# A hybrid attention layer on eight cores: a fourth place for the keys' rows, the sparse heads' exponentials in two parts, and two sets of transposes moved

## The chip, the cores and the metric

The kernel runs on all eight cores of one Trainium2 chip. Each core computes 128 of the 1024 output rows, and the cores don't talk to each other. The metric is the device time of the slowest core, in microseconds, median over runs.

## The reference, cut to what matters

```python
def reference(x, mem, ...):                      # x (1, 1024, 2048), mem (1, 256, 2048), float32
    hn = rms_norm(x, g_norm)
    aq, ak, av, bq, bk, bv, iq, ik, iw, cq, gate = split(hn @ w_in)
    oa = sliding_window_sink_attention(aq, ak, av, sinks, rel_bias)   # 16 heads of 64, own chunk and two before
    ob = indexed_sparse_attention(bq, bk, bv, iq, ik, iw, rel_bias)   # 4 heads of 128, the 256 best keys by an index score
    mk, mv = split(rms_norm(mem, g_mem) @ w_mem_kv)
    oc = memory_cross_attention(cq, mk, mv)                           # 4 heads of 128 over 256 memory rows
    y = concatenate([oa, ob, oc]) * silu(gate)
    return rms_norm(x + y @ w_out, g_final)
```

All arithmetic is float32. The kernel gets it from TensorE by splitting each operand into a high part (fp32r) and a low part, and by three products: high by high, high by low, low by high.

## The kernel before, in words

A core owns chunks `core` and `15 - core` of 64 rows. Its work is one list of 208 entries, PLAN (`plan`, L76), and every engine's program is a loop over that list with `if n == ..._AT` for what lies beside the entries. So the order on each engine is written out by hand, and the engines meet through semaphores that only count up. An engine takes its instructions strictly in program order: what stands behind a waiting instruction waits too.

The entries, in order: Q 0 to 15, the first projections of the core's own rows; IK 0 to 15, the index keys (one per 128 rows of x transposed, that is, of the model dimension), between them q k (the sparse queries times the keys' weights, from a tile wk of 256 KB) and S k (sparse logits over all keys); O 0 to 55, the own rows' remaining projections; MK and MV 0 to 15, the memory's keys and values; T and U and V, the output projection with the sparse heads' values between.

Weight tiles w (512 KB) go through five raw places (w_raw). ScalarE (ACT) copies a tile to its high part w_hi (`high`, L785), VectorE (DVE) or GpSimd subtracts for the low part w_lo (`low`, L1105, L728), TensorE (PE) waits for it (`split_ready`, L1495). `split_step` says beside which entry a tile is split. SyncE (SP) asks for every load in one queue, in the list's order (L601, L619, L631, L693), and waits before each until its place is free.

*Keys' rows.* x transposed comes in 16 tiles of 512 KB through x_raw (L488), NX = 3 places. For tile k ACT writes hn_hi (`x_high`, L777) and the square (`x_square`, L783), DVE writes hn_lo (`x_low`, L1096) and adds the square (`x_add`, L1103). SP asks for tile k once tile k - 3 has its low part and its square (`x_tile`, L627). Tiles 0 to 3 are asked for at IK 0, tile i + 3 at IK i, and the tile wk of q k at q k, in the same queue. W (4 KB per partition) holds the index scores from the first of them on; before that it isn't used. q k ends in bank 5; ACT and DVE copy it out as q_hi and q_lo, and q k + 1 waits for q_lo.

*Sliding heads.* At KZ_AT (O 52) PE turns the keys' rows kst into banks 4 to 6, ACT and DVE copy them out as kz_hi and kz_lo. At AQ_AT (O 54) PE waits for kz_lo and turns aq into banks 5 and 6; ACT and DVE copy out aqT and the two side halves (s.aqT_low counts them). At MK 0 come the first logits (L1802). At CQ_AT (MV 0) PE waits for cq (copied by ACT) and for aqT_low and turns cq into bank 6; DVE copies it to cqT. At MV 1 PE turns the first pair's probabilities SA into bank 6 too, and so waits for cqT. Two entries later they are multiplied with the values into bank 7.

*Sparse heads.* At T 5 DVE makes the logits SB of the second pair of heads, the maxima bm and, per free slot, the picked ones nv (s.b_pick). At B_EXP_AT (T 7) ACT runs ten exponentials in place, five for each pair hp, each with a sum. At T 9 DVE makes the reciprocals. From T 10 on PE turns SB two slots at a time (`B_P_AT`), ACT and DVE copy out PTB_hi (L1039, L1043) and PTB_lo (L1433), and U 0 waits for all nine slots.

Of the kernel before, what the change touches and what calls it, by code (L numbers as in the profile page):

```python
# [110 lines left out]

NRAW, NW, NX, NXW, NRING, NMT = 5, 4, 3, 4, 12, 4
NSQ = 4
# [82 lines left out]
CQ_AT = M0 + 1  # L196
KZ_AT, AQ_AT = AT["O", 52], AT["O", 54]
SCORE_AT = [AT["q", S_EARLY + 1], AT["S", S_EARLY], AT["q", S_EARLY + 2], AT["S", S_EARLY + 1]]
# [28 lines left out]
QUERY_AFTER_MEM = 15  # L227
B_EXP_AT, B_SUM_AT = B_S_AT[1] + 2, B_S_AT[1] + 4
B_Y_AT = AT["T", len(T_A) + len(T_C) - 1]
# [177 lines left out]
def hybrid_layer(nc, xT, xwT, x_rows, x_own, memT, mem_rows, gains, w_stream, sinks, rel_bias, one_hot, picks_in, free_in, g_final,  # L407
# [3 lines left out]
    with ctx:  # L411
# [75 lines left out]
        B = take(12 * KB)  # L487
        x_raw = at("x_raw", [P, NX, SEQ], F32, B)  # L488
        rstd_w = at("rstd_w", [P, NB, P], F32, B)
# [77 lines left out]
        def loaded(t):  # L567
# [6 lines left out]
            return s.w_loaded[SPLITS[t] % NRAW], 16 * (SPLITS[t] // NRAW + 1)  # L574

        def ring_of(t):
            return RING[t] % NW
# [11 lines left out]
        def _(sp):  # L589
# [37 lines left out]
            def x_tile(k):  # L627
                if k >= NX:
                    sp.wait_ge(s.x_low, k - NX + 1)
                    sp.wait_ge(s.xsq_done, k - NX + 1)  # L630
                sp.dma_start(x_raw[:, k % NX, :], xT[k]).then_inc(s.x_loaded[k % NX], 16)  # L631

# [120 lines left out]
        def _(act):  # L753
# [12 lines left out]
            def x_high(k):  # L766
# [8 lines left out]
                if k >= NRING:  # L775
                    act.wait_ge(s.w_used, AT["S", k - NRING] + 1)
                act.activation(hn_hi[:, k % NRING, :], x_raw[:, k % NX, :], ACT.Copy, scale=gT[:, k:k + 1]).then_inc(s.x_high, 1)  # L777

            def x_square(k):
                if k >= 3:  # L780
                    act.wait_ge(s.xsq_added, k - 2)
                dst = xsq_sum[:, :] if k == 0 else xsq[:, k % 2, :]
                act.activation(dst, x_raw[:, k % NX, :], ACT.Square).then_inc(s.xsq_done, 1)  # L783

# [53 lines left out]
            for n, (kind, i) in enumerate(PLAN):  # L838
# [182 lines left out]
                if n == T0:  # L1021
                    act.wait_ge(s.w_used, T0)
                    for t in range(2):
                        act.activation(mv[:, t, :], bank[2 + t], ACT.Copy, scale=mrstd[:, t:t + 1]).then_inc(s.mv_ready, 1)
                if n == B_EXP_AT:
                    act.wait_ge(s.b_pick, 4)
                    for hp in range(2):
                        for g, (a, z) in enumerate(GROUPS):
# [45 lines left out]
        def _(dve):  # L1074
# [17 lines left out]
            def x_low(k):  # L1092
                dve.wait_ge(s.x_high, k + 1)
                if k == 6:
                    dve.wait_ge(s.line_stored, 16 * LINE_STORES)
                dve.scalar_tensor_tensor(out=hn_lo[:, k % NRING, :], in0=x_raw[:, k % NX, :], scalar=gT[:, k:k + 1],  # L1096
                                         in1=hn_hi[:, k % NRING, :].bitcast(F32), op0=ALU.mult, op1=ALU.subtract).then_inc(s.x_low, 1)
# [138 lines left out]
            for n, (kind, i) in enumerate(PLAN):  # L1236
# [92 lines left out]
                if n == CQ_AT:  # L1329
                    dve.wait_ge(s.cq_turned, 1)  # L1330
                    dve.tensor_copy(cqT[:, :, :].rearrange("p a b -> p (a b)"), bank[6]).then_inc(s.cqT_ready, 1)
                for j in range(PAIRS):
# [152 lines left out]
        def _(pe):  # L1485
# [188 lines left out]
            def beside(n):  # L1674
# [59 lines left out]
                if n == CQ_AT:  # L1734
                    pe.wait_ge(s.own_evac, 4)
                    pe.wait_ge(s.aqT_low, 2)
                    turn(bank[6], [cq[:, P * b:P * b + P] for b in range(4)], s.cq_turned)
                for j in range(PAIRS):
# [8 lines left out]
                for j in range(PAIRS):  # L1747
                    if n == A_V_AT[j]:
                        pe.wait_ge(s.a_copied, j + 1)
                        if j == 0:  # L1750
                            pe.wait_ge(s.own_evac, 4)
                        else:
                            pe.wait_ge(s.y_low, j)
# [17 lines left out]
                for j in range(PAIRS):  # L1771
                    if n == A_T_AT[j]:
                        pe.wait_ge(s.a_probs, j + 1)
                        if j == 0:
                            pe.wait_ge(s.cqT_ready, 1)
                        else:
# [245 lines left out]
```

## Time and profile before

| | |
|---|---|
| median of 3 runs | 457.17 us (456.47 to 457.62) |
| profiled execution, its own time | 461.01 us |
| its span, slowest core (core 7) | 459.2 us |
| spans of the other cores | 446.7 to 454.1 us |
| PE busy | 416.5 us, 91% of the span |
| DVE busy | 332.4 us, 72% |
| ACT busy | 284.4 us, 62% |
| DMA | 106.07 MB, 231 GB/s on average |
| granted clock of PE, core 7 | 0.973 of full |

The span runs from the first to the last instruction of a core in one profiled execution. Busy times of an engine add up its instructions without waits. The weight loads of PE (PEld) run beside its matmuls. A line like L1096 is a line of the kernel; where a helper holds the instruction, the line is the helper's.

### The profile page before, as it was taken

To read this page: it belongs to the slowest core of one execution; us is meant where nothing else is said; L and a number is where in the kernel's file an instruction comes from. 1 tells how busy PE (TensorE), PEld (TensorE's weight loads), DVE (VectorE), ACT (ScalarE), POOL (GpSimd) and SP (SyncE) were. 2 spreads that over 40 slices of the span, in tenths; PEclk is the share of its full clock that TensorE was granted. 3 is DMA by queue.
4 is the path that set the end of the run, shared out by engine and by line. 5 is a ranking of instruction groups with operands and counts; after the bars stand their busy time and mean duration, and the time that the engine had idled before them with its cause. 6 is when DMAs were issued, how large, how long until landed. Compare 5 with 4: busy or idle time off the path is not lost. (4 is left out here: it accounts for less than half of the span.)

```text
span 459.2 us, 7013 instructions; the slowest of 8 cores (446.7 to 459.2 us)
## 1 busy us (share of the span) xinstructions
PE 416.5 (91%) x2536; PEld 360.2 (78%) x2536; DVE 332.4 (72%) x656; ACT 284.4 (62%) x439; POOL 88.9 (19%) x44
## 2 busy tenths in 40 slices
PE   5999668998969989998988799999997999999992
PEld 5798547996757878886876598998886899999971
DVE  3899898956438978999879878755787854443484
ACT  6797888845217576586579586654678744333363
POOL 0000000000006868876763000004000000000000
PEclk8899979999998999999999999999998999999998
DMA  8999467859786998889888994562675899633942
GB/s 212 301 308 304 144 213 228 261 138 238 148 268 158 290 324 295 269 244 304 239 299 221 264 390 160 169 190 95 211 247 190 233 297 375 190 136 96 360 142 91
DMA packets 39492, 106.07 MB, mean 231 GB/s; under 512 B 5090, under 2 KB 14578, under 8 KB 39458
## 3 DMA queue, kind: packets, MB, share of 16 engines
q1 hardware_dynamic: 38258, 102.92, 72.9%
q10 hardware_dynamic: 1200, 2.70, 2.5%
q8 instruction: 20, 0.33, 0.3%
q14 instruction: 14, 0.11, 0.1%
HBM read 103.85 MB, written 3.39 MB: 234 GB/s over the span
## 5 line engine op out<-in xcount | busy, mean ns | idle before, releaser
L793 ACT ACTIVATE w_hi<-w_raw 128x1024 fp32r<-128x1024 f32 (+1 forms) x136 | 143.2, 1058 | 100.8 <-PE bank L1492 57.3
L1112 DVE TENSOR_TENSOR w_lo<-w_raw,w_hi 128x1024 fp32r<-128x1024 f32 (+1 forms) x104 | 135.3, 1305 | 81.0 <-ACT w_hi L793 80.8
L732 POOL TENSOR_TENSOR w_lo<-w_raw,w_hi 128x1024 fp32r<-128x1024 f32 x32 | 76.9, 2420 | 161.9 <-DVE w_lo L1112 151.9
L1488 PE MATMUL bank<-w_hi,own_hi 128*128 128x512 f32 (+1 forms) x160 | 54.7, 391 | 8.7 <-DVE w_lo L1112 4.9
L1492 PE MATMUL bank<-w_hi,own_lo 128*128 128x512 f32 (+1 forms) x160 | 52.6, 377 | 0.0
L1490 PE MATMUL bank<-w_lo,own_hi 128*128 128x512 f32 (+1 forms) x160 | 52.5, 377 | 0.0
L1488 PEld LDWEIGHTS bank<-w_hi,own_hi 128*128 128x128 f32 x160 | 29.6, 193 | 18.5 <-issue 5.9
L1488 PE MATMUL bank<-q_hi,hn_hi 128*128 128x256 f32 (+2 forms) x128 | 40.5, 316 | 0.0
L1165 DVE TENSOR_SCALAR_CACHE_REDUCE count_junk<-W,cand 128x1024 bf16<-128x1024 f32 x31 | 39.5, 1273 | 0.5
L1490 PE MATMUL bank<-q_lo,hn_hi 128*128 128x256 f32 (+2 forms) x128 | 38.6, 301 | 0.0
L1492 PE MATMUL bank<-q_hi,hn_lo 128*128 128x256 f32 (+2 forms) x128 | 38.5, 301 | 0.0
L1488 PE MATMUL bank<-PTB_hi,w_hi 128*128 128x256 f32 (+1 forms) x128 | 38.0, 297 | 0.0
L1490 PE MATMUL bank<-PTB_lo,w_hi 128*128 128x256 f32 (+1 forms) x128 | 38.0, 297 | 0.0
L1492 PE MATMUL bank<-PTB_hi,w_lo 128*128 128x256 f32 (+1 forms) x128 | 37.8, 295 | 0.0
L1490 PEld LDWEIGHTS bank<-w_lo,own_hi 128*128 128x128 f32 x160 | 30.8, 193 | 5.7
L1492 PEld LDWEIGHTS bank<-w_hi,own_lo 128*128 128x128 f32 x160 | 30.8, 193 | 5.6
L1488 PE MATMUL bank<-w_hi,yT_hi 128*128 128x512 f32 x64 | 27.4, 428 | 1.8 <-DVE w_lo L1112 1.5
L1488 PEld LDWEIGHTS bank<-q_hi,hn_hi 128*128 128x128 f32 x128 | 25.0, 196 | 1.3 <-DVE q_lo L1203 0.5
L1490 PEld LDWEIGHTS bank<-q_lo,hn_hi 128*128 128x128 f32 x128 | 25.0, 195 | 1.3 <-issue 0.5
L1492 PE MATMUL bank<-w_hi,yT_lo 128*128 128x512 f32 x64 | 25.5, 399 | 0.0
L1492 PEld LDWEIGHTS bank<-q_hi,hn_lo 128*128 128x128 f32 x128 | 24.9, 195 | 0.7
L1490 PE MATMUL bank<-w_lo,yT_hi 128*128 128x512 f32 x64 | 25.4, 397 | 0.0
(262 smaller groups left out, 903.5 us busy)
## 6 DMA issues: line engine op xcount, KB each, us to landing
w_raw<-w_stream SPq DMA_DIRECT2D x105, 512.0 KB, 6.0
w_raw<-w_stream SPq DMA_DIRECT2D x16, 514.0 KB, 8.2
x_raw<-x_turned SPq DMA_DIRECT2D x16, 512.0 KB, 5.0
w_raw<-x_rows SPq DMA_DIRECT2D x16, 512.0 KB, 6.4
wk_raw<-w_stream SPq DMA_DIRECT2D x16, 256.0 KB, 5.6
xw_raw<-x_near_turned SPq DMA_DIRECT2D x16, 192.0 KB, 7.0
xn_raw<-mem_rows ACTq DMA_DIRECT2D x4, 512.0 KB, 8.0
memT_raw<-mem_turned SPq DMA_DIRECT2D x16, 128.0 KB, 7.3
```

The costliest lines, as they stand in the source:

```text
L732: pool.tensor_tensor(w_lo[:, ring_of(t), 0:w], raw_of(t, 0, w), w_hi[:, ring_of(t), 0:w].bitcast(F32), ALU.subtract)\
L793: act.activation(w_hi[:, ring_of(t), 0:w], raw_of(t, 0, w), ACT.Copy).then_inc(s.w_high, 1)
L1112: dve.tensor_tensor(dst, raw, hi.bitcast(F32), ALU.subtract).then_inc(s.w_low_dve, 1)
L1165: dve.tensor_scalar(count_junk[:, :], W[:, :], now.bitcast(F32), 0.0, ALU.is_ge, ALU.add, accum_out=count).then_inc(s.narrowed, 1)
L1488: pe.matmul(d, hi, r, start=start, stop=False)
L1490: pe.matmul(d, hi, r, start=False, stop=False)
L1492: last = pe.matmul(d, lo, r, start=False, stop=stop)
```

## The change

The keys' rows get a fourth place, and the fourth is W. The exponentials of the first pair of sparse heads move from entry T 7 to T 6, those of the second pair from T 7 to T 8. The turning of kst and its copies move from O 52 to O 51, that of aq from O 54 to O 53, on all three engines. cq is still turned beside MV 0, but into bank 7; the first turning of probabilities waits for aqT_low in place of cqT, and the first product with the values waits for cqT in place of cq's copy.

```diff
--- before.py
+++ after.py
@@ -109,7 +109,7 @@
 AT = {entry: n for n, entry in enumerate(PLAN)}
 ENTRIES = len(PLAN)
 
-NRAW, NW, NX, NXW, NRING, NMT = 5, 4, 3, 4, 12, 4
+NRAW, NW, NX, NXW, NRING, NMT = 5, 4, 4, 4, 12, 4
 NSQ = 4
 WARM = 10
 WW = 1032
@@ -194,7 +194,7 @@
 B_S_AT = [T0 + 2, T0 + 5]
 B_P_AT = [T0 + 10, T0 + 11, T0 + 12, T0 + 13, T0 + 14]
 CQ_AT = M0 + 1
-KZ_AT, AQ_AT = AT["O", 52], AT["O", 54]
+KZ_AT, AQ_AT = AT["O", 51], AT["O", 53]
 SCORE_AT = [AT["q", S_EARLY + 1], AT["S", S_EARLY], AT["q", S_EARLY + 2], AT["S", S_EARLY + 1]]
 SUMS_AT = AT["q", S_INDEX]
 TURN_AT = [AT["O", 0], AT["O", 1]]
@@ -225,7 +225,7 @@
 ST_AT = AT["O", GROUP_END[-1]]
 ST_ACT = (4, 5, 8)
 QUERY_AFTER_MEM = 15
-B_EXP_AT, B_SUM_AT = B_S_AT[1] + 2, B_S_AT[1] + 4
+B_EXP_AT, B_SUM_AT = [B_S_AT[1] + 1, B_S_AT[1] + 3], B_S_AT[1] + 4
 B_Y_AT = AT["T", len(T_A) + len(T_C) - 1]
 U_PLACES = ((0, 1, 2, 3), (4, 5, 6, 7))
 LINE_AT = [AT["Q", 4], AT["Q", 12]]
@@ -485,7 +485,7 @@
         cqT = at("cqT", [P, CH, P], F32, A + 4 * KB)
 
         B = take(12 * KB)
-        x_raw = at("x_raw", [P, NX, SEQ], F32, B)
+        x_three = at("x_three", [P, NX - 1, SEQ], F32, B)
         rstd_w = at("rstd_w", [P, NB, P], F32, B)
         relu_s = at("relu_s", [P, 2, SEQ], F32, B + 4 * KB)
         gsc = at("gsc", [P, 2 * 1024], F32, B)
@@ -572,6 +572,10 @@
             if KIND[t] == "V":
                 return s.n_loaded[i % 2], 16 * (KT // 2 + i // 2 + 1)
             return s.w_loaded[SPLITS[t] % NRAW], 16 * (SPLITS[t] // NRAW + 1)
+
+        def x_raw(k):
+
+            return W[:, :] if k % NX == NX - 1 else x_three[:, k % NX, :]
 
         def ring_of(t):
             return RING[t] % NW
@@ -628,7 +632,7 @@
                 if k >= NX:
                     sp.wait_ge(s.x_low, k - NX + 1)
                     sp.wait_ge(s.xsq_done, k - NX + 1)
-                sp.dma_start(x_raw[:, k % NX, :], xT[k]).then_inc(s.x_loaded[k % NX], 16)
+                sp.dma_start(x_raw(k), xT[k]).then_inc(s.x_loaded[k % NX], 16)
 
             def along_line(first, *steps):
                 return bass.AP(line_dram.tensor, line_dram.offset + first, [list(step) for step in steps])
@@ -774,13 +778,13 @@
                     act.wait_ge(s.iq_turned, 1)
                 if k >= NRING:
                     act.wait_ge(s.w_used, AT["S", k - NRING] + 1)
-                act.activation(hn_hi[:, k % NRING, :], x_raw[:, k % NX, :], ACT.Copy, scale=gT[:, k:k + 1]).then_inc(s.x_high, 1)
+                act.activation(hn_hi[:, k % NRING, :], x_raw(k), ACT.Copy, scale=gT[:, k:k + 1]).then_inc(s.x_high, 1)
 
             def x_square(k):
                 if k >= 3:
                     act.wait_ge(s.xsq_added, k - 2)
                 dst = xsq_sum[:, :] if k == 0 else xsq[:, k % 2, :]
-                act.activation(dst, x_raw[:, k % NX, :], ACT.Square).then_inc(s.xsq_done, 1)
+                act.activation(dst, x_raw(k), ACT.Square).then_inc(s.xsq_done, 1)
 
             def high(t):
                 act.wait_ge(*loaded(t))
@@ -1022,9 +1026,9 @@
                     act.wait_ge(s.w_used, T0)
                     for t in range(2):
                         act.activation(mv[:, t, :], bank[2 + t], ACT.Copy, scale=mrstd[:, t:t + 1]).then_inc(s.mv_ready, 1)
-                if n == B_EXP_AT:
-                    act.wait_ge(s.b_pick, 4)
-                    for hp in range(2):
+                for hp in range(2):
+                    if n == B_EXP_AT[hp]:
+                        act.wait_ge(s.b_pick, 4)
                         for g, (a, z) in enumerate(GROUPS):
                             v = SB[:, hp, a:z]
                             bias = bn[:, 2 * g + hp:2 * g + hp + 1] if g < 2 else nv[:, hp, g - 2:g - 1]
@@ -1093,7 +1097,7 @@
                 dve.wait_ge(s.x_high, k + 1)
                 if k == 6:
                     dve.wait_ge(s.line_stored, 16 * LINE_STORES)
-                dve.scalar_tensor_tensor(out=hn_lo[:, k % NRING, :], in0=x_raw[:, k % NX, :], scalar=gT[:, k:k + 1],
+                dve.scalar_tensor_tensor(out=hn_lo[:, k % NRING, :], in0=x_raw(k), scalar=gT[:, k:k + 1],
                                          in1=hn_hi[:, k % NRING, :].bitcast(F32), op0=ALU.mult, op1=ALU.subtract).then_inc(s.x_low, 1)
 
             def x_add(k):
@@ -1328,7 +1332,7 @@
                         last.then_inc(s.aqT_low, 1)
                 if n == CQ_AT:
                     dve.wait_ge(s.cq_turned, 1)
-                    dve.tensor_copy(cqT[:, :, :].rearrange("p a b -> p (a b)"), bank[6]).then_inc(s.cqT_ready, 1)
+                    dve.tensor_copy(cqT[:, :, :].rearrange("p a b -> p (a b)"), bank[7]).then_inc(s.cqT_ready, 1)
                 for j in range(PAIRS):
                     if n == A_Y_AT[j]:
                         y_low(j, turned_at(j))
@@ -1734,7 +1738,7 @@
                 if n == CQ_AT:
                     pe.wait_ge(s.own_evac, 4)
                     pe.wait_ge(s.aqT_low, 2)
-                    turn(bank[6], [cq[:, P * b:P * b + P] for b in range(4)], s.cq_turned)
+                    turn(bank[7], [cq[:, P * b:P * b + P] for b in range(4)], s.cq_turned)
                 for j in range(PAIRS):
                     if n == A_Y_AT[j]:
                         y_turn([j])
@@ -1748,7 +1752,7 @@
                     if n == A_V_AT[j]:
                         pe.wait_ge(s.a_copied, j + 1)
                         if j == 0:
-                            pe.wait_ge(s.own_evac, 4)
+                            pe.wait_ge(s.cqT_ready, 1)
                         else:
                             pe.wait_ge(s.y_low, j)
                         v = slice(P + CHUNK * (j // 4), P + CHUNK * (j // 4) + CHUNK)
@@ -1772,7 +1776,7 @@
                     if n == A_T_AT[j]:
                         pe.wait_ge(s.a_probs, j + 1)
                         if j == 0:
-                            pe.wait_ge(s.cqT_ready, 1)
+                            pe.wait_ge(s.aqT_low, 2)
                         else:
                             pe.wait_ge(s.a_copied, j)
                         turn(bank[6], [SA[:, j % 2, e, P * b:P * b + P] for e in range(2) for b in range(2)], s.a_turned)
```

## Rows read from the trace of the kernel before

**Rows 1.** The cores' spans and granted clocks.

```profile
core 4: 446.7 us, clock 0.973
...
core 7: 459.2 us, clock 0.973
```

**Rows 2.** Waits of SP's queue, 38 to 80 us: total, times, longest.

```profile
SPq L630 <- ACT xsq_sum L783: 11.9, 1, 11.9
```

**Rows 3.** Timeline of SP: start, us, what it issued (58 to 61, 64 to 72 us).

```profile
60.64 0.33 SPq L631 DMA_DIRECT2D x_raw<-x_turned  x1
...
65.49 0.43 SPq L601 DMA_DIRECT2D wk_raw<-w_stream  x1
...
70.75 0.43 SPq L601 DMA_DIRECT2D wk_raw<-w_stream  x1
```

**Rows 4.** Timeline of PE, keys' stage: start, us, what [idle before, releaser].

```profile
70.18 1.16 PE L1561 MATMUL bank<-bqT,wk_raw 128*128 128x128 f32 x8 [1.46 <-DMA wk_raw<-w_stream]
...
76.92 1.16 PE L1561 MATMUL bank<-bqT,wk_raw 128*128 128x128 f32 x8 [0.51 <-DMA wk_raw<-w_stream]
...
82.96 1.05 PE L1561 MATMUL bank<-bqT,wk_raw 128*128 128x128 f32 x8
```

**Rows 5.** Timeline of DVE, keys' stage.

```profile
66.71 1.28 DVE L1096 SCALAR_TENSOR_TENSOR hn_lo<-x_raw,gT,hn_hi 128x1024 fp32r<-128x1024 f32 x1
...
73.73 0.69 DVE L1203 TENSOR_TENSOR q_lo<-bank,q_hi 128x512 fp32r<-128x512 f32 x1
...
80.27 0.69 DVE L1203 TENSOR_TENSOR q_lo<-bank,q_hi 128x512 fp32r<-128x512 f32 x1
...
85.53 0.69 DVE L1203 TENSOR_TENSOR q_lo<-bank,q_hi 128x512 fp32r<-128x512 f32 x1
```

**Rows 6.** Timeline of PE on core 1, then on core 5, at q 2.

```profile
77.94 1.16 PE L1561 MATMUL bank<-bqT,wk_raw 128*128 128x128 f32 x8 [1.87 <-DMA wk_raw<-w_stream]
...
77.94 1.16 PE L1561 MATMUL bank<-bqT,wk_raw 128*128 128x128 f32 x8 [0.18 <-DMA wk_raw<-w_stream]
```

**Rows 7.** Timeline of PE, around the memory keys.

```profile
249.43 1.09 PE L1506 MATMUL bank<-ident,aq 128*128 128x128 f32 x8 [1.70 <-DVE kz_lo L1318]
...
254.71 0.35 PE L1488 MATMUL bank<-kz_hi,aqT_hi 128*128 128x256 f32 x1 [1.38 <-DVE side_lo L1326]
...
257.68 0.66 PE L1506 MATMUL bank<-ident,cq 128*128 128x128 f32 x4 [0.24 <-ACT cq L937]
...
262.96 0.63 PE L1506 MATMUL bank<-ident,SA 128*128 128x128 f32 x4 [1.82 <-DVE cqT L1331]
```

**Rows 8.** Timeline of ACT, the same stretch.

```profile
259.50 1.06 ACT L793 ACTIVATE w_hi<-w_raw 128x1024 fp32r<-128x1024 f32 x1 [1.88 <-DMA w_raw<-w_stream]
...
261.76 0.19 ACT L1010 ACTIVATION_READ_ACCUMULATOR SA<-SA,neg 128x1 f32 x1
```

**Rows 9.** Timeline of SP, the same stretch.

```profile
248.30 0.69 SPq L619 DMA_DIRECT2D w_raw<-w_stream  x1
```

**Rows 10.** Instructions of L1032 and L1417: ns min/median/max, first and last start.

```profile
L1032 ACT ACTIVATION_READ_ACCUMULATOR SB<-SB,nv x6: 187/187/188, 343.1 to 346.2; 128x1 f32 x6
...
L1417 DVE SCALAR_TENSOR_TENSOR nv<-picks,bn,nv x2: 221/222/224, 339.9 to 340.0; 128x3 f32<-128x3 f32 x2
```

**Rows 11.** Timeline of DVE behind the exponentials.

```profile
347.36 1.22 DVE L1112 TENSOR_TENSOR w_lo<-w_raw,w_hi 128x1024 fp32r<-128x1024 f32 x1 [3.99 <-ACT w_hi L793]
```

**Rows 12.** Timeline of PE at T 10.

```profile
346.43 0.66 PE L1506 MATMUL bank<-ident,SB 128*128 128x128 f32 x4 [0.90 <-ACT SB L1032]
...
348.64 0.51 PE L1488 MATMUL bank<-w_hi,yT_hi 128*128 128x512 f32 x1 [1.54 <-DVE w_lo L1112]
```

**Rows 13.** Busy us by stretch: PE, PEld, DVE, ACT, POOL, clock, DMA, GB/s.

```profile
350.00:353.00 3.00, 3.00 (x16) 2.81 (x14) 2.93 (x9) 1.07 (x2) 0.00 (x0) 0.52 0.75 213
```

**Rows 14.** Timeline of PE on core 0, the first U.

```profile
351.30 0.47 PE L1488 MATMUL bank<-PTB_hi,w_hi 128*128 128x512 f32 x1 [0.65 <-DVE PTB_lo L1433]
```

**Rows 15.** Timeline of PE at q 9.

```profile
136.99 1.35 PE L1561 MATMUL bank<-bqT,wk_raw 128*128 128x128 f32 x8 [3.75 <-DMA wk_raw<-w_stream]
```

## The prediction

> **What bounds it now.** I first read the spans of the cores [rows 1]: the time is the slowest core's, here core 7. The profiled execution took 461.0 us for a span of 459.2, so 1.8 us lie around it. TensorE (PE) works nearly throughout, so in the timeline of PE I looked for the few places where it stands idle, asked for each what ended the wait, and then what would end it next. The change touches three.
>
> *Keys' stage (50 to 97 us).* The rows of x come through three places, and SyncE (SP) asks for them and for the keys' weights wk in one order. SP's waits show it held 11.9 us at x tile 3, until ScalarE (ACT) has squared tile 0 [rows 2]. Every later x tile holds it in the same way, and the wk tiles stand behind them: wk 1 was asked for only at 65.49 and wk 2 at 70.75 [rows 3], and PE stood 1.46 us for wk 1 and 0.51 us for wk 2 [rows 4]. From there to 105 us PE has no such wait.
>
> *Around the memory keys (243 to 263 us).* PE stood 1.70 us ahead of the turning of aq (for kz_lo), 1.38 us ahead of the first sliding logits (for side_lo), 0.24 us ahead of the turning of cq and 1.82 us ahead of the turning of the first probabilities (for cqT) [rows 7].
>
> *Sparse heads' exponentials (341 to 361 us).* Ten exponentials, each with a read of the accumulator, hold ACT until 346.2 + 0.19 = 346.4 [rows 10]. The tile of w behind them comes late: VectorE (DVE) stood 3.99 us for it [rows 11]. PE stood 0.90 us for the exponentials and 1.54 us for w_lo [rows 12]. From 350 to 353 its clock was 0.52 of full, so nearly all the time at the lower of its two levels (1.2 against 2.4 GHz) [rows 13].
>
> **Part by part.** *Fourth x place.* No compute instruction and no DMA is added. SP now waits for tile k-4 in place of k-3, so tile 3 goes out right behind tile 2 and each later one a step sooner. Tile 7 will wait for x_low(3), which let tile 6 go at 60.64, an issue of 0.33 us [rows 3]; so wk 1 goes out at 61.0, not 65.49. How long a load takes: wk 2 was asked for at 70.75 and used at 76.92, so 6.2 us [rows 3, 4]. Wk 1 is there by 67.2; PE would be free for it at 70.18 - 1.46 = 68.72. That wait goes whole. Ahead of wk 2 stands tile 9, which will wait for x_low(5), done at 66.71 + 1.28 = 68.0 [rows 5]; so wk 2 goes out at 68.4 and is there by 74.6. PE, now 1.5 us early, wants it at 74.9. It also wants q_lo(1): 73.73 + 0.69 = 74.4 [rows 5], just in time. Gain on core 7: 1.46 + 0.51 = **2.0 us**. Late next would be DVE: one group (two x tiles, one q_lo) takes it 85.53 - 80.27 = 5.3 us [rows 5], and PE 82.96 - 76.92 = 6.0 us [rows 4]; so PE keeps the lead. The line's stores are in SP's order too, but wait only for a line that was ready long before. Tile 3 (512 KB) now loads beside the end of the first stage, where it could hold up a w tile by its own length, at most the 6.2 us of such a load shared with the others in flight, say a quarter, 1.5 us, and at least by nothing. It is issued behind them, so I take nothing. And the gain is kept: the next loads (wk 8, the first w tiles, the table builds) wait for PE's progress, so they shift with it. Other cores: PE's wait for wk 2 alone was 1.87 us on core 1 and 0.18 us on core 5 [rows 6], so the gain lies between 0.2 and some 2.4 us (both wk tiles). As the slowest core is what is timed, and slow ones have the long waits, I charge a usual run with 1.75.
>
> *cq turned into bank 7; the first turn of probabilities waits for aqT_low.* The same four transposes and one copy. The wait for cqT, 1.82 us, goes. Late next are the probabilities: ACT's last read of that pair is 261.76 + 0.19 [rows 8], so the turning starts at 262.0, not 262.96: **0.95 us**. They sit on ACT behind the w tile that landed at 259.50 after a wait of 1.88 us [rows 8], so nothing in this stage starts them sooner. cqT is now wanted first by the A product four us further on: hidden.
>
> *kz and aq turned sooner* (O 52 to 51, O 54 to 53: 12 and 8 transposes, 3 and 6 copies on ACT, 3 and 6 subtractions on DVE, no DMA). ACT gets to the kz copies one w split (1.06 us) sooner, and kz_lo, done at 249.4, comes near 247.8. PE, with one entry less ahead of it, stands some 1.7 us again, but turns aq 1.6 us sooner; the memory keys start 1.3 us sooner. Then PE wants cq, whose copy stands on ACT behind another w tile: 257.68 again [rows 7]. So on core 7 it is worth nothing; on a core whose tile landed sooner up to 1.3 us, stopped again by the probabilities. What is late: the w tile for O 54 is split 1.4 us later, so SP asks some 0.7 us later for the one that lands at 259.50. That was asked for at 248.30 [rows 9] and took 11.2 us, five more than wk 2, so it lay in a queue, and 0.7 us is covered; uncovered it costs 0.7. Bounds of the stage: +0.2 to +1.8 us. I take 0.95, and 0.9 for a usual run.
>
> *Exponentials in two parts.* The same ten. Part one goes to entry T 6 and waits there for the picks, 339.9 + 0.22 and a second of the pair: 340.25 [rows 10]. Queued behind it on ACT: the w tile for T 9 (before, split ahead of the exponentials), the copy of PT, the tile for T 10. ACT will do: part one (half of 4.8 us) to 342.6, tile 9 to 343.6, PT to 344.1, tile 10 to 345.1, two yT copies, part two to 347.8, tile 11 to 348.8. DVE has tile 9 at 344.8, where PE wants it at 343.9: a stall of 0.9 us. T 9 ends at 346.2, and PE waits for part two until 347.8: 1.6 us. So 2.5 us of stalls in place of 0.90 + 1.54 = 2.44 [rows 12]. DVE gets tile 11 at 348.8; before, it took it up at 348.9, behind the tile of 347.36 [rows 11]. From there DVE is the bound: on core 0 PE waited 0.65 us at the first U for the last PTB_lo [rows 14]. So what PE wins is taken back: between -0.3 and +0.3 us; I take **0.1**.
> The rows also show what the low clock costs: 3 us at half speed [rows 13] is 1.5 us of PE's work, 1.7 with its edges. If one stall of 2.4 us becomes two apart, the clock may stay up. The Trainium skill (TensorE: Matmul & The Clock Gate, What's actually happening) says that idleness lowers the clock and steady work raises it again; by it, with PE the bound, the sum would be 1.7 us lower. Core 0's wait for DVE speaks against that.
>
> **Sum.** 461.0 - 2.0 - 0.95 - 0.1 = 458.0 for an execution like the profiled one, which stood 3.8 us above the median of the three runs, 457.17. A usual run: 457.17 - 1.75 - 0.9 - 0.1 = **454.4 us**. About 0.3%, 1.4 us, is what a measurement of this kernel can tell from no change.
>
> **Rivals.**
> (a) *Something takes the keys' stage back.* q_lo(1) is only 0.5 us early; if DVE leads, or the w tiles after 100 us land when they did, 0.9 + 0.1 us stay: 456.2. Against: DVE's group is 5.3 us to PE's 6.0. Chance 0.14.
> (b) *The split of the exponentials costs.* The low clock begins at the first of the two stalls and lasts over both, another 3 us at half speed: 454.4 + 1.5 = 455.9. For: ACT's order puts two w tiles behind part one. Against: DVE has 3.99 us of slack there [rows 11]. Chance 0.10.
> (c) *The clock stays up and DVE is not the bound*: 454.4 - 1.7 = 452.7. Chance 0.08.
> (d) *Slower: the table builds and first w tiles, 103 to 138 us.* Core 7 stood 3.75 us there for wk 9 [rows 15], core 4 did not, and core 4 ended 12.5 us sooner [rows 1]. If the cores reach this stretch more nearly together and the slowest has that wait a second time and 0.7 us more, it is 454.4 + 4.4 = 458.8. It decides once the added wait passes 2.8 + 1.4 = 4.2 us. The Trainium skill (HBM Reference, Specifications) has the two cores of a pair share one memory's bandwidth, which would be its mechanism. Chance 0.05.
> (e) *The change does not do what it says*: another wait holds SP ahead of wk: 457.2, 0.05. SP's waits name only the squares and x_low.
>
> **Numbers.** Forecast 0.58 (own range 453.2 to 455.7). Faster by over 0.3%: forecast, (c) and a little of (b), 0.68. Within: (a), (e), most of (b), 0.27. Slower: 0.05. The range 452.6 to 457.0 takes in forecast, (a), (b), (c) and the bounds of the unknown costs.
>
> **What would show it.** Right: SP not held at tile 3; wk 1 asked for near 61; PE's waits for wk 1 and wk 2 gone, first scores 2 us sooner; in place of the wait for cqT one for SA, 0.9 us shorter; PE's wait for the copy of cq grown on the slowest core; two stalls around the exponentials of some 2.5 us in sum, and the first U as far behind entry T 6 as before. Wrong: a new wait of PE on q_lo or hn_lo at 70 to 80 us; w tiles landing later against PE's progress; part two over 1.6 us behind T 9, or the first U sooner or later by over 0.5 us.

## The result, and the profile after

The changed kernel took 467.43 us (median of 4 runs, 465.76 to 469.25), the kernel before 457.39 (4 runs, 456.47 to 457.99): a ratio of 1.0235, 95% interval 1.0183 to 1.0287. The forecast was 454.4 us in a range of 452.6 to 457.0, so it missed by 13 us, and no rival reached this far. Experiments on four other chips, below, find what made it slow in the kernel before as often as in the changed one; the first chip was not measured again. For reading all times that follow, one thing is needed: in some executions, of every kernel here, the two cores of a pair (0 and 1, 2 and 3, and so on) show a granted clock of 0.81 for some 160 us and end some 12 us later, and the comparison keeps such executions where both dies have them.

The spans and granted clocks of the cores in the profiled execution after (its own time is 469.25 us):

```profile
core 0: 466.1 us, clock 0.911
...
core 3: 458.8 us, clock 0.914
...
core 7: 467.5 us, clock 0.906
```

Before, no core was under 0.973 [rows 1]. All eight cores have the lower mean here, so it is not one core's accident. Where in time it lies, the busy times by stretch show. Core 7 after (columns: stretch and length, PE, PEld, DVE, ACT, POOL, each with its instructions, then granted clock, DMA share, GB/s):

```profile
67.00:72.00 5.00, 5.00 (x34) 4.53 (x33) 5.00 (x5) 5.00 (x6) 0.00 (x0) 1.00 0.68 221
72.00:112.00 40.00, 39.13 (x225) 34.94 (x224) 27.74 (x27) 22.59 (x27) 0.00 (x0) 0.81 0.66 199
112.00:152.00 40.00, 39.96 (x188) 32.46 (x187) 25.77 (x49) 18.95 (x23) 9.92 (x4) 0.79 0.75 205
152.00:192.00 40.00, 40.00 (x199) 35.32 (x199) 31.41 (x80) 23.27 (x28) 29.92 (x13) 0.81 0.78 267
192.00:232.00 40.00, 40.00 (x195) 34.75 (x194) 33.69 (x90) 23.93 (x30) 27.44 (x12) 0.81 0.83 247
232.00:262.00 30.00, 27.42 (x145) 22.25 (x144) 24.79 (x50) 23.85 (x36) 14.27 (x7) 1.00 0.96 271
```

Core 7 before, the same stretches:

```profile
72.00:112.00 40.00, 37.94 (x243) 32.83 (x241) 28.69 (x29) 24.80 (x28) 0.00 (x0) 1.00 0.78 220
112.00:152.00 40.00, 35.14 (x190) 28.53 (x189) 24.15 (x48) 15.96 (x20) 9.92 (x4) 0.96 0.81 195
152.00:192.00 40.00, 38.65 (x221) 33.36 (x220) 34.65 (x89) 25.52 (x31) 32.75 (x15) 1.00 0.89 288
192.00:232.00 40.00, 37.93 (x189) 30.70 (x188) 35.04 (x89) 25.50 (x31) 28.35 (x12) 1.00 0.94 279
```

From 72 to 232 us the clock is 0.81 after and (but for one short dip) 1.00 before. PE is busier after (159.1 of 160 us against 149.7) and does less (807 matmuls against 843). That is how a slower engine looks in this view: more busy time for fewer instructions, with the waits eaten up. The matmuls show it as well. At 150 us two 128x512 products of w_hi or w_lo take 0.69 to 0.70 us after, and the next two start 0.52 us behind them,

```profile
149.95 0.69 PE L1496 MATMUL bank<-w_hi,own_lo 128*128 128x512 f32 x2
150.47 0.70 PE L1492 MATMUL bank<-w_hi,own_hi 128*128 128x512 f32 x2
```

and before 0.62 to 0.63 us, with starts 0.47 us apart:

```profile
150.17 0.63 PE L1490 MATMUL bank<-w_lo,own_hi 128*128 128x512 f32 x2
150.64 0.62 PE L1492 MATMUL bank<-w_hi,own_lo 128*128 128x512 f32 x2
```

The Trainium skill (TensorE: Matmul & The Clock Gate, Seeing it yourself) has such a third level: a current limit takes a whole die to 13/16 once three of its cores run dense matmuls, and holds it while the load lasts. The level agrees (0.81). The rest does not: all eight cores run dense matmuls in every execution here, and the runs below show the level in about a third of the pairs of cores, mostly in one pair of a die and not in the other, and it ends while PE goes on at 91% busy (27.42 of 30 us above).

**The steps themselves** came out nearly as forecast, and this can be seen beside the clock. Core 7 after, SP's timeline in the keys' stage:

```profile
60.80 0.36 SPq L635 DMA_DIRECT2D W<-x_turned  x1
61.21 0.42 SPq L605 DMA_DIRECT2D wk_raw<-w_stream  x1
65.26 3.25 SPq L635 DMA_DIRECT2D x_three<-x_turned  x2
68.57 0.42 SPq L605 DMA_DIRECT2D wk_raw<-w_stream  x1
```

Wk 1 goes out at 61.21 and wk 2 at 68.57 (forecast 61.0 and 68.4; before 65.49 and 70.75 [rows 3]). PE's timeline in that stage no longer has a wait there (compare [rows 4]):

```profile
68.89 1.05 PE L1565 MATMUL bank<-bqT,wk_raw 128*128 128x128 f32 x8
...
75.21 1.24 PE L1565 MATMUL bank<-bqT,wk_raw 128*128 128x128 f32 x8
```

PE's timeline around the memory keys, where [rows 7] had 1.70, 1.38, 0.24 and 1.82 us, and then at T 9, T 10 and the first U:

```profile
254.16 1.09 PE L1510 MATMUL bank<-ident,aq 128*128 128x128 f32 x8 [1.38 <-DVE kz_lo L1322]
...
265.34 1.12 PE L1510 MATMUL bank<-ident,cq 128*128 128x128 f32 x4 [3.04 <-ACT cq L941]
...
353.43 0.51 PE L1492 MATMUL bank<-w_hi,yT_hi 128*128 128x512 f32 x1 [0.86 <-DVE w_lo L1116]
356.27 0.66 PE L1510 MATMUL bank<-ident,SB 128*128 128x128 f32 x4 [1.19 <-ACT SB L1036]
...
369.57 0.47 PE L1492 MATMUL bank<-PTB_hi,w_hi 128*128 128x512 f32 x1 [0.65 <-DVE PTB_lo L1437]
```

The waits for side_lo and for cqT are gone and the wait for cq has grown, as forecast; the wait for SA that the forecast put in place of cqT's isn't there on this core. Around the exponentials two stalls stand in place of one pair (0.86 and 1.19 us; forecast 0.9 and 1.6), and the first U waits for DVE (0.65 us, on this core not there before).

### The profile page after: what moved, and what is told of

Same layout as the page of the kernel before. It is cut to its first block and busy times, and to the rows that moved or that the text cites. A ratio compares the mean times of both kernels' runs of the same rounds, so it can differ in the third digit from the quotient of the medians.

```text
span 467.5 us, 7012 instructions; the slowest of 8 cores (458.8 to 467.5 us)
## 1 busy us (share of the span) xinstructions
PE 435.2 (93%) x2536; PEld 378.8 (81%) x2536; DVE 331.6 (71%) x656; ACT 284.7 (61%) x439; POOL 88.8 (19%) x44
## 5 line engine op out<-in xcount | busy, mean ns | idle before, releaser
L1492 PE MATMUL bank<-w_hi,own_hi 128*128 128x512 f32 (+1 forms) x160 | 57.4, 410 | 6.2 <-DVE w_lo L1116 5.9
L1494 PE MATMUL bank<-w_lo,own_hi 128*128 128x512 f32 (+1 forms) x160 | 55.3, 397 | 0.0
L1496 PE MATMUL bank<-w_hi,own_lo 128*128 128x512 f32 (+1 forms) x160 | 55.3, 396 | 0.0
L1492 PEld LDWEIGHTS bank<-w_hi,own_hi 128*128 128x128 f32 x160 | 32.3, 209 | 14.3 <-issue 5.9
L1496 PEld LDWEIGHTS bank<-w_hi,own_lo 128*128 128x128 f32 x160 | 33.4, 209 | 5.8
L1494 PEld LDWEIGHTS bank<-w_lo,own_hi 128*128 128x128 f32 x160 | 33.5, 209 | 5.6
L1492 PEld LDWEIGHTS bank<-q_hi,hn_hi 128*128 128x128 f32 x128 | 27.8, 217 | 1.3 <-issue 0.3
L1494 PEld LDWEIGHTS bank<-q_lo,hn_hi 128*128 128x128 f32 x128 | 27.7, 217 | 1.4 <-issue 0.6
L1496 PEld LDWEIGHTS bank<-q_hi,hn_lo 128*128 128x128 f32 x128 | 27.7, 217 | 0.7
L1492 PEld LDWEIGHTS bank<-PTB_hi,w_hi 128*128 128x128 f32 x128 | 24.1, 188 | 2.0 <-DVE w_lo L1116 1.1
```

The source lines that it names most:

```text
L1492: pe.matmul(d, hi, r, start=start, stop=False)
L1494: pe.matmul(d, hi, r, start=False, stop=False)
L1496: last = pe.matmul(d, lo, r, start=False, stop=stop)
```

## The experiments

Each was timed beside the kernel before on its own chip: the first four kernels on one chip, the next four on a second, then three, then one. Because the 0.81 level hits single pairs, I read each kernel in two ways: how many pairs have it (a mean clock of either core under 0.95), and the mean span of the cores that don't. The errors given are standard errors with cores taken as independent, so they are rough.

| kernel | executions, of them with a pair at 0.81 | pairs at 0.81 | mean span of the other cores, us |
|---|---|---|---|
| before (four chips) | 55, 45 | 78 of 220 | 451.6 ± 0.2 |
| whole change (c, e, l) | 30, 19 | 32 of 120 | 449.0 ± 0.3 |
| whole change, first comparison | 4, 4 | 10 of 16 | 448.4 ± 1.0 |
| a_place | 6, 4 | 10 of 24 | 451.0 ± 0.9 |
| b_rest | 6, 4 | 8 of 24 | 450.0 ± 0.7 |
| d_oldwait | 6, 5 | 7 of 24 | 451.4 ± 0.7 |
| f_zeros | 8, 4 | 9 of 32 | 446.4 ± 0.5 |
| g_exp_together | 6, 3 | 5 of 24 | 449.0 ± 0.6 |
| h_turns_late | 8, 8 | 12 of 32 | 449.2 ± 0.5 |
| j_cq_only | 4, 3 | 6 of 16 | 450.1 ± 0.7 |
| k_cq_first | 6, 5 | 9 of 24 | 448.4 ± 0.6 |

The three stages were also read from PE's timeline on the profiled cores at full clock. The cores reach a stage up to 16 us apart, so each stage is taken between two instructions of its own: the keys' stage from the first q 0 product to the first `ikT,iqT`, the memory keys from the start of O 50 to the first turning of SA, the exponentials from the last turning of SA ahead of them to the first U. The table has PE's waits in each, and how long it lasts, as means in us:

| kernel (cores) | waits for wk | keys' stage lasts | waits, memory keys | memory keys last | waits, exponentials | exponentials last |
|---|---|---|---|---|---|---|
| before (8) | 1.31 | 43.93 ± 0.25 | 4.05 | 20.78 ± 0.23 | 2.67 | 21.06 ± 0.17 |
| whole change (c, e, l: 22) | 0.00 | 42.51 ± 0.15 | 3.14 | 20.59 ± 0.46 | 3.12 | 20.69 ± 0.00 |
| a_place (4) | 0.00 | 42.21 ± 0.23 | 4.25 | 21.38 ± 0.82 | 3.52 | 20.81 ± 0.01 |
| b_rest (8) | 1.27 | 44.10 ± 0.19 | 2.98 | 20.58 ± 0.86 | 3.09 | 20.69 ± 0.00 |
| d_oldwait (4) | 0.65 | 43.95 ± 0.37 | 3.67 | 20.34 ± 0.29 | 3.17 | 20.83 ± 0.02 |
| g_exp_together (8) | 0.00 | 42.17 ± 0.11 | 3.38 | 20.81 ± 0.59 | 3.11 | 20.82 ± 0.00 |
| h_turns_late (6) | 0.00 | 41.91 ± 0.12 | 3.34 | 19.98 ± 0.21 | 3.03 | 20.69 ± 0.01 |
| j_cq_only (4) | 0.65 | 44.05 ± 0.62 | 3.12 | 19.70 ± 0.11 | 3.27 | 20.80 ± 0.00 |
| k_cq_first (8) | 0.00 | 42.30 ± 0.32 | 2.70 | 19.50 ± 0.36 | 3.10 | 20.69 ± 0.00 |

Waits and lengths don't always move together: where the granted clock falls to 0.5 inside a stage, PE is busy for longer and waits less. So the lengths decide.

The theories at the outset: *trigger*, the change takes PE's waits at 68 to 77 us away and its denser work brings the low level; *chance*, the level comes to either kernel alike, from outside of the program.

**The parts, and the whole.** a_place is the kernel before with the fourth place only; b_rest the change without it; d_oldwait has the fourth place, but SP waits as with three; c_whole is the whole change.

```diff
-                if k >= NX:
-                    sp.wait_ge(s.x_low, k - NX + 1)
-                    sp.wait_ge(s.xsq_done, k - NX + 1)
+                if k >= NX - 1:
+                    sp.wait_ge(s.x_low, k - NX + 2)
+                    sp.wait_ge(s.xsq_done, k - NX + 2)
```

(d_oldwait, against a_place.)

> The kernel before with the fourth place for the keys' rows alone. Theory D (density): the place takes PE's waits for wk 1 and wk 2 away on all cores at once, and the chip answers that with a granted clock of 0.81 from about 75 to 232 us, as in the profile of the whole change; then this kernel shows mean clocks of 0.91 on most cores and 464 to 469 us, and where cores keep 0.97, spans 1.5 to 2 us below before. Theory C (chance): the low state fell on the executions of the whole change by luck; then most executions here have 0.97 and take 455 to 456 us.

> The whole change without the fourth place (three places, SP waits as before). All its edits lie behind 240 us, after the low clock began. Theory D: no 0.81 stretch, clocks of 0.97 as before, 456 to 457 us (0.95 us from the wait for cqT, nothing from the exponentials). Rival L (the low state is caused by the later parts): 465 us and more.

> The kernel before with four places, but SP still waits for tile k-3: the same memory, W written by DMA, the timing of before. Theory D: no 0.81 stretch, 457 us, the same as before. Rival W (the use of W itself, or four semaphores, does it): like the place alone.

> The whole change again, for more executions beside before on this chip. Theory D: nearly every execution has at least one die at a mean clock of 0.91, the time is 465 to 469 us, and cores that keep 0.97 end at 444 to 455 us, 2 to 4 us below those of before. Theory C: most executions take 454 to 455 us.

Medians: a_place 466.32, b_rest 465.81, d_oldwait 470.96, c_whole 464.97 us, and the kernel before 467.38 us, 10 us above its first measurement. On this chip the trigger theory falls: ten of eleven executions of the kernel *before* had it, 18 of its 44 pairs, whole change and before alike. All that was expected by it of b_rest and d_oldwait (456 to 457 us and no stretch) missed, and so did the chance theory's "most executions" at 0.97: the level is more frequent than it assumed. What is left at full clock is small and has the sign of the forecast; a_place's cores end 0.4 us (± 1.0) sooner than those of before on this chip, where 1.5 to 2 were expected. The stages tell more than the spans: with the fourth place the waits for wk are gone and the keys' stage is 1.7 us shorter (a_place), without it they stay (b_rest). In d_oldwait SP sends wk as before,

```profile
65.55 0.44 SPq L604 DMA_DIRECT2D wk_raw<-w_stream  x1
...
70.90 0.43 SPq L604 DMA_DIRECT2D wk_raw<-w_stream  x1
```

against 65.49 and 70.75 [rows 3], and PE waits for wk on three of its four cores at full clock (0.32 to 1.45 us). So it is SP's wait that mattered, not the place in W.

**Where the level can begin.** d_oldwait's core 2 (and 3) has it much later than the profile after had. Its busy times by stretch:

```profile
205.00:252.00 47.00, 40.31 (x204) 32.24 (x203) 42.70 (x85) 33.61 (x49) 26.31 (x12) 1.00 0.90 275
253.00:293.00 40.00, 40.00 (x261) 36.79 (x260) 29.41 (x74) 24.99 (x55) 0.00 (x0) 0.81 0.69 231
...
373.00:412.00 39.00, 39.00 (x251) 37.00 (x251) 16.66 (x16) 15.01 (x16) 0.00 (x0) 0.82 0.72 247
413.00:460.00 47.00, 46.63 (x321) 42.49 (x320) 24.08 (x25) 19.64 (x21) 0.00 (x0) 1.00 0.55 181
```

It goes from 252 to 411 us, while cores 0, 1, 4 and 5 stay at full clock and 6 and 7 have it from 27 to 187 us. In every profile it lasts 159 to 160 us, whatever PE does at its end: here PE is 99% busy behind it.

**The whole change twice more, on other chips.**

> The whole change once more, on whatever chip it gets. Chance theory: the 0.81 level comes to pairs of cores at random, to this kernel as often as to the one before (between a tenth and two thirds of the pairs of either), and where no pair has it the slowest core ends at 452 to 457 us; cores at full clock have a mean span of 448 to 450 us. Trigger theory (the change makes TensorE's work dense enough for the level): this kernel has it in at least twice as many pairs as the kernel before on the same chip.

Measured: 463.99 us (11 runs) against 466.84 (16), ratio 0.9928 (0.9871 to 0.9985); 13 of 44 pairs against 22 of 64; cores at full clock 449.0 against 451.8 us.

> The whole change a third time. Chance theory: in some six executions about a third of the pairs have the 0.81 level in either kernel, and the cores at full clock have a mean span of 448.5 to 449.5 us against 451 to 452 us before. Trigger theory: the pairs of this kernel have it at least twice as often as those of the kernel before, as on the first chip, and the median is 5 us or more above the kernel before.

Measured: 465.66 us (13 runs) against 466.32 (17), ratio 0.9964 (0.9891 to 1.0037); 12 of 52 pairs against 17 of 68; 449.0 against 451.7 us. Both theories had stated their numbers, and chance has it on these chips: over four of them 32 of 120 pairs of the changed kernel and 78 of 220 of the one before. In l_whole3's profile core 4 is at 0.81 from 27 us on, in the first stage, before anything that the change touches:

```profile
15.00:26.00 11.00, 10.42 (x62) 7.93 (x61) 9.29 (x17) 9.03 (x18) 0.00 (x0) 1.00 0.98 293
27.00:60.00 33.00, 29.24 (x167) 25.17 (x165) 29.31 (x54) 29.81 (x49) 0.00 (x0) 0.81 0.90 285
...
146.00:186.00 40.00, 40.00 (x197) 35.23 (x196) 33.10 (x88) 23.26 (x28) 31.17 (x14) 0.81 0.84 280
188.00:228.00 40.00, 37.72 (x205) 31.72 (x204) 35.28 (x83) 24.20 (x28) 28.29 (x13) 1.00 0.80 244
```

Cores 6 and 7 of the same die stay at 0.980 and 0.987 in that execution, and core 6 ends at 444.4 us, core 4 at 465.9.

**Does the level answer to what PE is fed?** f_zeros: behind the first stage one side of nearly every product is zero.

```diff
-                act.activation(w_hi[:, ring_of(t), 0:w], raw_of(t, 0, w), ACT.Copy).then_inc(s.w_high, 1)
+                act.activation(w_hi[:, ring_of(t), 0:w], raw_of(t, 0, w), ACT.Copy, scale=1.0 if real(t) else 0.0).then_inc(s.w_high, 1)
...
-                act.activation(q_hi[:, k % 2, :], bank[5], ACT.Copy).then_inc(s.q_high, 1)
+                act.activation(q_hi[:, k % 2, :], bank[5], ACT.Copy, scale=0.0).then_inc(s.q_high, 1)
```

> The whole change, but with TensorE fed zeros: the split weight tiles behind the first stage and the sparse queries are multiplied with 0.0 as they are copied, high and low parts, so that from 70 us on one side of nearly every product is zero; instructions, loads and waits are the same in number and size. If the 0.81 level answers to what TensorE draws (a limit on load), it is gone in all executions from 80 us on, in all pairs, and the time is 452 to 457 us. If it answers to the instruction stream alone (how busy TensorE is), or to the chip and its surroundings, it comes as often as in the whole change, some 2 of 4 executions at least, with 160 us to a stretch, and the times reach 465 us.

458.76 us; 9 of 32 pairs, in 4 of 8 executions, eight of them at mean clocks of 0.91 to 0.93 as in the other kernels and one at 0.95, and times up to 464.5. So with zeros from 70 us on eight of the nine stretches were, by their mean clocks, as long as elsewhere. The profiled execution had no such pair, so it isn't shown whether they began in the first stage, which was fed real data, and so not whether zeros prevent one from beginning. Its cores at full clock are 2.6 us faster than the whole change's; I have no reason for that from the rows.

**Does it answer to how busy PE is?** i_two_products leaves the product high by low out wherever three are added.

```diff
-                for d, r in zip(dsts, rhs_lo):
-                    pe.matmul(d, hi, r, start=False, stop=False)
```

> The whole change with two products in place of three wherever operands come in a high and a low part: high by low is left out, on all cores. TensorE then has about a third less to do from 80 us on, and waits for loads and for the other engines instead. If the 0.81 level answers to how busy TensorE is, it comes in fewer executions than in the kernel before on the same chip, or in none, and shorter. If it comes from outside of the kernel, it is there in about a third of the pairs as before, again for 160 us, and costs less, since TensorE is not the bound. The time itself falls by some tens of us by either, to between 380 and 430 us.

431.06 us against 468.59 (ratio 0.9202, 0.914 to 0.9265), less of a gain than a third of PE's work: it waits for loads now. PE stands still more here and the clock falls to 0.5 more often, so all mean clocks are lower. The profiled execution has the level in cores 0 to 3, with mean clocks of 0.874 to 0.876; the others have 0.912 to 0.933. Core 0:

```profile
161.00:190.00 29.00, 23.88 (x106) 18.96 (x107) 26.68 (x73) 17.54 (x21) 25.86 (x11) 0.81 0.88 296
...
285.00:319.00 34.00, 33.47 (x200) 29.00 (x200) 27.94 (x76) 21.53 (x43) 6.32 (x2) 0.81 0.70 209
332.00:356.00 24.00, 18.09 (x116) 15.17 (x115) 18.74 (x28) 15.68 (x23) 0.00 (x0) 1.00 0.78 251
```

Again some 160 us, from 160 to 319, and with PE busy 82% of its first 29 us (23.88). By the two groups of mean clocks (0.86 to 0.88, and over 0.90) 5 of 24 pairs had it, in 4 of 6 executions; on the same chip it was 21 of 44 in 11 of 11 for the kernel before, and 15 of 40 for j_cq_only and k_cq_first. So it may come less often with less work; six executions don't settle it.

**The small steps one by one.** g_exp_together puts all ten exponentials back at T 7, h_turns_late the turning of kst and aq back at O 52 and O 54, j_cq_only is the kernel before with cq in bank 7 and its two waits:

```diff
-B_EXP_AT, B_SUM_AT = [B_S_AT[1] + 1, B_S_AT[1] + 3], B_S_AT[1] + 4
+B_EXP_AT, B_SUM_AT = [B_S_AT[1] + 2, B_S_AT[1] + 2], B_S_AT[1] + 4
...
-KZ_AT, AQ_AT = AT["O", 51], AT["O", 53]
+KZ_AT, AQ_AT = AT["O", 52], AT["O", 54]
...
-                    turn(bank[6], [cq[:, P * b:P * b + P] for b in range(4)], s.cq_turned)
+                    turn(bank[7], [cq[:, P * b:P * b + P] for b in range(4)], s.cq_turned)
```

> The change with all ten exponentials back at T 7. By the forecast's step: one stall of some 0.9 and 1.5 us around T 9 and the exponentials as in the kernel before instead of two of 0.86 and 1.19 us; on cores at full clock the mean span is 0.1 us above the whole change's, so nothing that a measurement can tell. Rival (the split keeps the clock up): cores at full clock are 1.5 us slower than the whole change's, with a low clock of 3 us at 350 us as before.

> The change with kst and aq turned at O 52 and O 54 again; cq stays in bank 7. By the forecast's step the move is worth nothing on the slowest core, since the wait only passes on to the copy of cq: the waits of TensorE from 243 to 263 us sum to the same within 0.3 us, and cores at full clock have the whole change's mean span within 0.7 us. Rival: the move is worth 1.3 us by itself, and the waits sum to 1.3 us more here.

> The kernel before with cq turned into bank 7 and the two waits changed, nothing else. By the forecast's step TensorE's wait for cqT (0.4 to 1.8 us on six of eight cores, 0.65 us on average) goes, a wait for the first probabilities of under 0.9 us may stand in its place, and cores at full clock have a mean span 0.3 to 0.9 us below the kernel before. Rival (the wait only passes on to the probabilities): the waits from 240 to 272 us sum to 3.6 us as before.

Medians: 461.57, 465.18 and 464.71 us (the first two against 466.84, the third against 468.59), ruled by the pairs at 0.81. *The exponentials.* Spans are 449.0 us together and apart, and the waits 3.11 and 3.12. But the stage itself can be told to the hundredth, since it hardly differs between cores: 20.82 us together, 20.69 apart, so the split is worth 0.13 us. Core 0 of g_exp_together has the old pair of stalls, from the last turning of SA to the first U:

```profile
336.84 0.60 PE L1510 MATMUL bank<-ident,SA 128*128 128x128 f32 x4
...
342.83 0.66 PE L1510 MATMUL bank<-ident,SB 128*128 128x128 f32 x4 [0.93 <-ACT SB L1036]
345.03 0.50 PE L1492 MATMUL bank<-w_hi,yT_hi 128*128 128x512 f32 x1 [1.55 <-DVE w_lo L1116]
...
357.65 0.47 PE L1492 MATMUL bank<-PTB_hi,w_hi 128*128 128x512 f32 x1 [0.65 <-DVE PTB_lo L1437]
```

and core 0 of c_whole:

```profile
332.25 0.60 PE L1510 MATMUL bank<-ident,SA 128*128 128x128 f32 x4
...
352.93 0.47 PE L1492 MATMUL bank<-PTB_hi,w_hi 128*128 128x512 f32 x1 [0.65 <-DVE PTB_lo L1437]
```

The clock answers too. With the exponentials together it falls to 0.5 in this stage on 11 of 28 cores at full clock (six of eight of the kernel before), apart on none of 44. Yet that gains next to nothing, because DVE bounds the end of the stage: together, the stage lasts 20.80 to 20.84 us without the low clock and 20.80 to 20.96 with it, on ten of the eleven cores. Only core 4 of the kernel before, which had it for 7 us, took 22.22.

*The turning.* Moving it to O 51 and O 53 brings PE to MK 0 1.8 us sooner (12.0 us behind the start of O 50, 13.8 in h_turns_late), and its waits up to SA fall by 0.2 us. But the time passes to the wait for cq: 1.5 us on average over the whole change's 22 cores, from nothing to 4.27. And here too the clock takes part. On the seven of these cores where that wait was 1.9 us or more, it came in one piece and the clock fell to 0.5 behind it (two cores of g_exp_together had 1.97 and 2.39 us without that). Core 1 of e_whole2 (PE's timeline, then busy times by stretch):

```profile
247.16 1.11 PE L1510 MATMUL bank<-ident,cq 128*128 128x128 f32 x4 [4.27 <-ACT cq L941]
```

```profile
246.00:253.00 7.00, 5.84 (x22) 5.26 (x22) 6.08 (x13) 4.10 (x10) 0.00 (x0) 0.52 1.05 308
```

These seven take 21.9 to 25.5 us from O 50 to SA, the other fifteen 18.6 to 20.3, the kernel before 20.1 to 22.0, h_turns_late 19.6 to 20.7 without a low clock there. On average the stage is 0.6 us (± 0.5) longer with the early turning than without it, and the spans are 449.0 against 449.2: that the move gains anything isn't shown.

*cq in bank 7:* the waits fall from 4.05 to 3.12 us, 0.93, the stage from 20.78 to 19.70, and the mean span is 1.1 us (± 0.8) below the kernel before on the same chip (451.2). No wait for the first probabilities takes its place on the four cores seen; core 1:

```profile
252.12 0.60 PE L1506 MATMUL bank<-ident,cq 128*128 128x128 f32 x4
255.37 0.60 PE L1506 MATMUL bank<-ident,SA 128*128 128x128 f32 x4
```

**A further step: cq copied sooner.**

```diff
-                    if n == PAIR_END[p]:
-                        act.wait_ge(s.w_used, n)
+                    if n == PAIR_END[p] - (p == 3):
+                        act.wait_ge(s.w_used, PAIR_END[p])
```

> The whole change, and ScalarE copies cq ahead of the weight tile that stands before it in its order. In the whole change TensorE waited for the copy of cq 1.4 us on average over 16 cores, up to 4.3 us. If ScalarE's order is the cause, this wait goes, and cores at full clock end 0.5 to 1.4 us sooner than the whole change's 449.0. If the loads are (tiles that land late, one behind the other), the same time appears as a wait for w_lo a few entries later, and the mean span stays within 0.5 us.

465.51 us against 468.59. The wait for cq falls to 0.77 us and less, but one for the probabilities takes its place, up to 2.59 us on core 3, because ACT stands for one w tile after the other:

```profile
253.07 1.06 ACT L797 ACTIVATE w_hi<-w_raw 128x1024 fp32r<-128x1024 f32 x1 [1.04 <-DMA w_raw<-w_stream]
...
255.67 1.06 ACT L797 ACTIVATE w_hi<-w_raw 128x1024 fp32r<-128x1024 f32 x1 [1.14 <-DMA w_raw<-w_stream]
...
257.92 0.19 ACT L1014 ACTIVATION_READ_ACCUMULATOR SA<-SA,neg 128x1 f32 x1
```

So part of the wait comes from late loads. But the waits fall from 3.14 to 2.70 us, the clock falls to 0.5 in this stage on none of eight cores, and the stage lasts 19.50 us (± 0.36) against 20.59 (± 0.46): ACT's order has its part too. Spans of 448.4 (± 0.6) against 449.0 (± 0.3) can't tell it from nothing.

## Why the prediction was wrong

**The step that failed is the sum.** "A usual run: 457.17 - 1.75 - 0.9 - 0.1 = 454.4 us" takes the runs shown as what a run of this kernel is. In the profile no pair is at 0.81; the four timed runs have no clocks on record, but their 456.5 to 458.0 us lie below every execution of this kernel that had such a pair (465.2 us and more). On four other chips 45 of 55 executions of the same kernel had one, with medians of 466.3 to 468.6 us. One such stretch is worth 11.9 us: with it cores of the kernel before end at 463.5 us on average, without it at 451.6; those with a mean clock near 0.86, which fits two stretches though no profile shows one, end at 480. The rivals had no place for it: each asked what the clock does in stalls ((b) and (c)), none what it does while PE works. The rows could not have given the level, since it stands nowhere in the trace of before.

**The keys' stage** held: wk 1 and wk 2 asked for within 0.2 us of the times worked out, no new wait, the lead not taken by DVE (rival (a) falls, and (e) with it). Its size: the 1.97 us of waits on core 7 are gone. For a usual core 1.75 was charged, where PE's waits for wk were 1.31 us on average and the stage got 1.4 us shorter (1.7 with the place alone). Rival (d)'s wait for wk 9 stands on one of the 22 cores as long as before (3.68 us, core 7 of e_whole2) and on none longer.

**cqT** held: 0.95 forecast, 0.93 in j_cq_only. **kz and aq** held in the overlap, since the wait went to the copy of cq, but not in the price: the low clock that this wait brings (7 of 22 cores) was in no term. With both edits the stage got 0.2 us (± 0.5) shorter, not 0.9.

**The exponentials** held: 0.1 forecast, 0.13 measured between together and apart (20.82 and 20.69 us). The second stall was 1.19 us, not 1.6; from there DVE bounds, with 0.65 us at the first U. The clock no longer fell at T 10 in the profile after, where [rows 13] had 0.52,

```profile
353.00:370.00 17.00, 14.29 (x72) 10.80 (x73) 14.57 (x30) 14.76 (x31) 0.00 (x0) 1.00 0.63 190
```

so rival (c) was right on the clock and rival (b) wrong, yet (c)'s 1.7 us did not show, for the reason that stood against it: DVE is the bound, and the low clock costs the stage some 0.1 us.

**In sum**: 2.75 us were forecast for a usual run. The three stages together got 2.0 us (± 0.6) shorter (1.4, 0.2 and 0.4; the last is 0.1 without core 4 of the kernel before), and the mean span at full clock fell by 451.6 - 449.0 = 2.6 us (± 0.4). In executions in which all pairs are at full clock, the slowest core's median is 457.4 us (11 executions) against 459.6 (10). So the change is some 0.5% faster like for like, and the first comparison, 2.35% slower, compared executions with the level against executions without. That the mean span fell by nearly the 2.75 us of the forecast may be in part luck, since the stages give less. And even where no pair had the level, 457.4 us lies above the range's 457.0: such executions of the kernel before take 459.6 us on these chips, 2.4 more than the 457.17 that the sum starts from.

**What stays open.** Why the first comparison had the level in 10 of 16 pairs of the changed kernel and in no execution of the kernel before (by the clocks of its profile and the times of four runs). Five executions without any are far rarer than chance makes likely (10 of 55 were on the other chips), so the conditions of those runs differed, by chip or by hour; nothing in the traces names what. On the four other chips the change doesn't bring the level (27% of its pairs against 35%). Whether it did on the first chip, where the two kernels differed so clearly, isn't shown, because neither was run there again.

## What to carry to other kernels

Look at the granted clock of every core before explaining a difference of some per cent: a level that holds for a third of the kernel outweighs every wait that one edit can remove, and it may be missing from all the runs that one has of before. When a run contradicts a sum, compare the local waits first; if each step is there as worked out, the loss is elsewhere, and the kernel *before* should be run again, on the same chip and on others, before the change is blamed. Measure a stage between two of its own instructions: idle time in a fixed window misses the cores that are early, and idle time alone misses what a low clock takes. A wait taken from a queue that is fed by late loads passes on to the next copy in that queue (side_lo to cq, cq to SA), so only the one that ends last is worth anything; and several short waits that become one long one can cost more than their sum, because the clock falls behind it.

## What the hardware showed

A third clock level between the two: 0.81, in pairs of cores, for 159 to 160 us at a time, beginning at 27, 71 to 73, 160 or 252 us of the span. It costs 11.9 us here, although 160 us at 0.81 would be 30 us of full clock lost (160 x 0.19): two 128x512 matmuls start 0.52 us behind the two before them, where it was 0.47 (11% more, where 1/0.81 would be 23%), and core 7's 10 us of waits in that stretch shrink to 1. Both cores of a pair began it within 0.3 us of each other, each counted from its own span's start, in every profile. In a_place, d_oldwait, h_turns_late, j_cq_only and l_whole3 the other pair of the die didn't have it; in the profile after all four pairs had it, in i_two_products the two of one die.

The lower level, 0.5 (1.2 GHz), came behind single waits of 1.9 to 4.45 us near 250 us of the span, on 13 of 38 cores of the whole change, b_rest and g_exp_together. Near 340 us it came behind the pair of stalls of 0.9 and 1.5 us on 11 of 28 cores, and on none of the 44 where the exponentials were apart and the stalls were 0.9 and 1.2 us.
